# A triangular inverse kept in two orientations: one product a level and a 32x32 block transpose in place of two products

## The chip, the cores and the metric

The kernel runs on one core of a Trainium2 chip. Its time is the time of one execution on the device in microseconds (us). Engines: PE is TensorE, DVE is VectorE, ACT is ScalarE, POOL is GpSimd, SP is SyncE, which issues the DMAs.

## The reference

Four transformer blocks over 256 tokens of width 1024, in fp32: a gated delta rule block and an MLA block, each with a SwiGLU feed-forward layer, and then two blocks whose mixer joins RWKV-7, differential attention, a spatial gating unit and forgetting attention, each with a convolutional GLU layer. Two of these mixers need the inverse of a unit triangular matrix. In the delta rule it stands in the reference itself:

```
a = where(strict, einsum("bhncd,bhnjd->bhncj", k_beta, k) * decay, 0.0)
t_inv = triangular_solve(eye + a, broadcast_to(eye, a.shape), left_side=True, lower=True)
u = einsum("bhncj,bhnjv->bhncv", t_inv, v_beta)
```

RWKV-7 is written as a scan over tokens, where each step changes the state by a product with itself; the kernel computes it for blocks of 128 tokens, and that form needs the same kind of inverse:

```
sa = einsum('bhvk,bhk->bhv', state, -kk_t)
state = state * w_t[:, :, None, :] + sa[..., None] * b_t[:, :, None, :] + v_t[..., None] * k_t[:, :, None, :]
```

## The kernel before

The program writes each part of the model as one generator per engine (`delta_t`, `delta_v`, `delta_a` and `delta_p` for the delta rule on PE, DVE, ACT and POOL; `inv_t`, `inv_v`, `inv_a` and `inv_p` for RWKV's inverse). Each generator yields the name of its next step. A plan puts all steps of all parts into one list, and every engine then issues its own instructions in that order; there is no other scheduling. `weave` builds the list: a part has a start and a distance between its steps, and all steps are sorted by that place. In the delta rule's stretch the weight matmuls of the projections are 0.5 apart, each of them 12 matmuls of 128x256 columns (L552 to L554 in turn: the weights are split into a high and a low part, and a product is three matmuls). The rest is placed between them, so that PE has projections to do while another engine works for the inversion. The split of the weights is made by ACT (L532) and DVE (L540) or POOL (L548).

The delta rule treats 16 heads in four groups (`sg` 0 to 3, so four inversions), with two groups in work at a time. RWKV has one inversion in each of its two layers. An inversion holds eight 128x128 matrices, as four diagonal 32x32 blocks each: a tile of 128 partitions x 8 x 32 numbers. The helper `tiles` (L560) multiplies such tiles block by block, 32 matmuls of 32x32 for one product. The blocks are inverted by doubling: at the start X0 = I - A0, where A0 holds the elements below the diagonal of the 2x2 blocks. Then level l = 1 to 4 takes P_l, the part of A that joins blocks of that size (POOL, L1352 in the delta rule, L2918 in RWKV), and computes G = P_l X on PE, then I - G on DVE (L1221, L2870), and then the new X as a product with it. A matmul takes its left operand transposed, so each level needs X and X transposed (XT), and both are kept:

- before the levels a product with the identity makes XT of X0 (step `XT0` on PE, evicted by ACT, L1291; in RWKV `("X", 0)`, L2897),
- at each level PE computes the new XT and then the new X, two products in one step (`("XT", l)`, in RWKV `("X", l)`); DVE copies the first from PSUM (L1224, L2873), ACT the second (L1295, L2901).

In RWKV the two names are exchanged, since there A is transposed. After level 4 the 32x32 blocks are joined into 64x64 and 128x128 (steps 5 and 6), and these are left as they are.

Names of the rest that stands near: L972 and L565 are broadcasts and transposes on PE, L1093 spreads the decay of a later group, L1217 computes X0, L1347 and L1371 on POOL mask the scores and split the output of an earlier group. In the second half of the model L2462 spreads the forgetting gates, L2416 masks them on DVE after ACT's L2433; L2576 and L2577 compute RWKV's 128x128 score matrices, which DVE masks at L2680; L2048 belongs to the spatial gating, L2201 and L2211 to differential attention.

Of the kernel before, what the change touches and what calls it, by code (L numbers as in the profile page):

```python
# [199 lines left out]
class Issue:  # L200


    def __init__(self, e, kind):
# [8 lines left out]
        if kind == "v":  # L212
            self.stt, self.rec, self.red, self.scan = e.scalar_tensor_tensor, e.reciprocal, e.tensor_reduce, e.tensor_tensor_scan

# [123 lines left out]
def build_program(nc, A, out):  # L338
    ctx = ExitStack()
    with ctx:  # L340
# [738 lines left out]
        def delta_t(pe, sg):  # L1079
# [108 lines left out]
        def delta_v(ve, sg):  # L1188
# [23 lines left out]
            V64 = all8(psum[4 + 2 * p])  # L1212
# [4 lines left out]
            ve.tt(Xc, col8("cI"), Sc, OP.subtract).then_inc(*S.v((sg, "X", 0)))  # L1217
            for l in range(1, 5):
# [4 lines left out]
                ve.wait_ge(*S.t[sg, "XT", l])  # L1223
                ve.cp(XTc, hi8).then_inc(*S.v((sg, "XT", l)))  # L1224
# [45 lines left out]
        def delta_a(ac, sg):  # L1270
# [12 lines left out]
            hi8, V8, W8, W64 = all8(psum[4 + 2 * p][:, 256:512]), all8(psum[5 + 2 * p][:, 0:256]), all8(psum[5 + 2 * p][:, 256:512]), all8(psum[5 + 2 * p])  # L1283
# [1529 lines left out]
        def inv_t(pe, l):  # L2813
# [3 lines left out]
            yield "X", 0  # L2817
            pe.wait_ge(*S.v["XT", 0])
            pe.wait_ge(*S.a["T", 1])
            tiles(pe, hi8, at8(XTc8), col8("cI"), DIAG).then_inc(*S.t(("X", 0)))  # L2820
            for lv in range(1, 5):
                yield "Y", lv
                pe.wait_ge(*S.p["P", lv])
                pe.wait_ge(*(S.a["X", 0] if lv == 1 else S.v["X", lv - 1]))
                tiles(pe, lo8, at8(P8[lv - 1]), Xc8, DIAG).then_inc(*S.t(("Y", lv)))
                yield "X", lv
                pe.wait_ge(*S.v["Y", lv])
                pe.wait_ge(*(S.a["gg"] if lv == 1 else S.a["XT", lv - 1]))
                tiles(pe, hi8, at8(XTc8), Sc8, DIAG).then_inc(*S.t(("X", lv)))
# [24 lines left out]
        def inv_v(ve, l):  # L2854
# [11 lines left out]
            ve.tt(XTc8, col8("cI"), Sc8, OP.subtract).then_inc(*S.v(("XT", 0)))  # L2866
            for lv in range(1, 5):
# [4 lines left out]
                ve.wait_ge(*S.t["X", lv])  # L2872
                ve.cp(Xc8, hi8).then_inc(*S.v(("X", lv)))  # L2873
# [14 lines left out]
        def inv_a(ac, l):  # L2888
# [6 lines left out]
            yield "Xv", 0  # L2895
            ac.wait_ge(*S.t["X", 0])
            ac.act(Xc8, hi8, ACT.Copy).then_inc(*S.a(("X", 0)))  # L2897
            for lv in range(1, 5):
                yield "XTv", lv
                ac.wait_ge(*S.t["XT", lv])  # L2900
# [28 lines left out]
        def rw_steps(l):  # L2929
# [3 lines left out]
            out_ += [[("M", 0, 0), ("M", 0, 1)], [("Mv", 0, 0), ("Mv", 0, 1)], ["Ac", ("M", 1, 0)], ["XT0", ("P", 1), ("M", 1, 1), ("Mv", 1, 0)], [("X", 0), ("Xv", 0), ("Mv", 1, 1)]]  # L2933
# [479 lines left out]
```

## Time and profile before

| | us |
|---|---|
| three runs | 1637.96, 1626.87, 1632.53 |
| their median | 1632.53 |
| the profiled execution's span, first to last instruction | 1632.8 |

The profiled execution's time outside its span is not listed. How it is read: a line of the page gives an engine's busy time, its share of the span and its number of instructions. "PEclk" is the clock that TensorE was granted, 1.00 being 2.4 GHz. Delta rule's stretch: about 100 to 335 us. RWKV's two inversions: about 945 to 990 us and 1325 to 1370 us.

### The profile page before, as it was taken

The page shows a single profiled execution, that of the slowest core. Times are in us where ns is not written, and L with a number is a line of the kernel's source. Part 1 is how long each engine was busy: PE and PEld are TensorE (multiplying, and loading weights), DVE is VectorE, ACT ScalarE, POOL GpSimd, SP SyncE. Part 2 cuts the span into 40 slices and gives each one's busy share as a digit, 9 for nine tenths or more (in the row PEclk, how much of TensorE's full clock was granted, in tenths as well). Part 3 has the DMA queues.
Part 4 walks back from the last instruction along what each step waited for, and adds up shares of the span by engine and source line. Part 5 has one row for each costly group of instructions (what it writes and reads, how often), then busy time and mean ns, then how long its engine had stood idle before and what let it go on. Part 6 is the DMA issues. An engine that isn't in the chain of part 4 may idle for free.

```text
span 1632.8 us, 35394 instructions
## 1 busy us (share of the span) xinstructions
PE 1537.7 (94%) x15328; PEld 1394.5 (85%) x15328; DVE 1084.3 (66%) x1795; ACT 881.5 (54%) x1452; POOL 394.8 (24%) x271
## 2 busy tenths in 40 slices
PE   6999998999999988999999888999999988999999
PEld 6888897879998787899988777899988777799987
DVE  5664464357779777587997756776747665676664
ACT  7554573346444555644446655566645664566652
POOL 0143353232443100154322230012210131012220
PEclk9999998899999999999999999999999997999999
DMA  7322220346888534498863302555542310455550
GB/s 283 104 104 80 80 104 30 131 155 252 331 331 350 187 135 155 178 350 317 335 253 139 129 3 79 207 206 181 181 157 89 130 53 28 182 179 177 185 181 26
DMA packets 40188, 275.90 MB, mean 169 GB/s; under 512 B 4576, under 2 KB 4832, under 8 KB 8672
## 3 DMA queue, kind: packets, MB, share of 16 engines
q1 hardware_dynamic: 40032, 273.63, 45.3%
q8 instruction: 121, 1.98, 0.5%
q14 instruction: 35, 0.29, 0.1%
HBM read 272.57 MB, written 1.05 MB: 168 GB/s over the span
## 4 chain that ended last, share of the span: by engine, by line
PE 78%; DVE 9%; ACT 7%; issue 3%; DMA 1%; POOL 1%; ACTq 0%; SPq 0%; POOLq 0%
PE ps L552 21%; PE ps L553 21%; PE ps L554 21%; PE ps L560 4%; DVE wl L540 3%; PE ps L565 2%; ACT wh L532 2%; DMA ring<-in_ws 1%; PE ps L2201 1%; DVE hTl L709 1%; PE ps L972 1%; ACT ps L771 1%; PE ps L1093 0%; POOL hTl L715 0%; PE ps L2987 0%
## 5 line engine op out<-in xcount | busy, mean ns | idle before, releaser
L540 DVE TENSOR_TENSOR wl<-ring,wh 128x1024 fp32r<-128x1024 f32 (+5 forms) x376 | 472.4, 1264 | 304.5 <-ACT wh L532 302.5
L532 ACT ACTIVATE wh<-ring 128x1024 fp32r<-128x1024 f32 (+4 forms) x428 | 436.8, 1027 | 415.5 <-PE ps L554 409.6
L552 PE MATMUL ps<-hTh,wh 128*128 128x256 f32 (+1 forms) x1912 | 550.8, 288 | 7.7 <-DVE hTl L709 3.5
L554 PE MATMUL ps<-hTh,wl 128*128 128x256 f32 (+1 forms) x1912 | 544.0, 285 | 2.4 <-issue 2.4
L553 PE MATMUL ps<-hTl,wh 128*128 128x256 f32 (+1 forms) x1912 | 542.7, 284 | 0.0
L552 PEld LDWEIGHTS ps<-hTh,wh 128*128 128x128 f32 (+1 forms) x1912 | 364.7, 191 | 15.9 <-DVE wl L540 5.8
L554 PEld LDWEIGHTS ps<-hTh,wl 128*128 128x128 f32 (+1 forms) x1912 | 362.0, 189 | 2.7 <-issue 2.6
L553 PEld LDWEIGHTS ps<-hTl,wh 128*128 128x128 f32 (+1 forms) x1912 | 363.8, 190 | 0.2
L548 POOL TENSOR_TENSOR wl<-ring,wh 128x1024 fp32r<-128x1024 f32 x52 | 143.7, 2763 | 361.5 <-ACT wh L532 361.5
L1500 DVE SCALAR_TENSOR_TENSOR arena<-arena 128x1024 f32<-128x1024 f32 x96 | 164.9, 1735 | 0.0
L552 PE MATMUL ps<-wh,acts 128*128 128x512 f32 x366 | 145.2, 397 | 0.8 <-DVE wl L540 0.8
L553 PE MATMUL ps<-wl,acts 128*128 128x512 f32 x366 | 145.1, 396 | 0.0
L554 PE MATMUL ps<-wh,acts 128*128 128x512 f32 x366 | 145.0, 396 | 0.0
L552 PE MATMUL ps<-wh,hTh 128*128 128x512 f32 (+4 forms) x288 | 110.5, 384 | 10.1 <-DVE arena L1981 9.5
L554 PE MATMUL ps<-wh,hTl 128*128 128x512 f32 (+4 forms) x288 | 105.8, 367 | 0.0
L553 PE MATMUL ps<-wl,hTh 128*128 128x512 f32 (+4 forms) x288 | 105.8, 367 | 0.0
L560 PEld LDWEIGHTS ps<-arena 32*32 32x32 f32 x4960 | 58.9, 109 | 29.7 <-issue 24.6
L560 PE MATMUL ps<-arena 32*32 32x32 f32 x4960 | 67.5, 198 | 17.5 <-issue 17.2
L552 PEld LDWEIGHTS ps<-wh,acts 128*128 128x128 f32 x366 | 68.9, 188 | 17.5 <-DVE wl L540 1.0
L554 PEld LDWEIGHTS ps<-wh,acts 128*128 128x128 f32 x366 | 68.9, 188 | 16.8
L553 PEld LDWEIGHTS ps<-wl,acts 128*128 128x128 f32 x366 | 68.9, 188 | 16.5
L565 PE MATMUL ps<-cst,arena 128*128 128x128 f32 x344 | 58.6, 292 | 24.5 <-DVE arena L697 13.9
(469 smaller groups left out, 2122.5 us busy)
## 6 DMA issues: line engine op xcount, KB each, us to landing
ring<-in_ws SPq DMA_DIRECT2D x197, 1024.0 KB, 5.1
arena<-in_ws SPq DMA_DIRECT2D x48, 1024.0 KB, 7.9
ring<-in_ws SPq DMA_DIRECT2D x5, 768.0 KB, 4.4
ring<-in_ws SPq DMA_DIRECT2D x4, 512.0 KB, 4.0
ring<-in_ws SPq DMA_DIRECT2D x2, 780.0 KB, 4.1
rowt<-in_rowp SPq DMA_DIRECT2D x2, 610.0 KB, 5.1
x_sb<-in_x SPq DMA_DIRECT2D x2, 512.0 KB, 4.3
arena<-in_rowp SPq DMA_DIRECT2D x2, 512.0 KB, 6.3
```

The lines of the kernel that those rows point to most:

```text
L532: ac.act(unit_hl(u)[0], unit_src(u), ACT.Copy).then_inc(*W.a(("hi", u)))
L540: ve.tt(l, unit_src(u), h, OP.subtract).then_inc(*W.v(("lo", u)))
L548: po.tt(l, unit_src(u), h, OP.subtract).then_inc(*W.p(("lo", u)))
L552: pe.mm(o_, lh, rh, start=start, stop=False)
L553: pe.mm(o_, lh, rl, start=False, stop=False)
L554: return pe.mm(o_, ll, rh, start=False, stop=stop)
L560: m = pe.mm(o_[c:c + w, j, :], lhs(j)[r:r + w], rhs[r:r + w, j, :], start=True, stop=True)
L565: return pe.transpose(o_, i_, C["ident"][0:k, 0:k])
L709: ve.tt(hTl[:, k, :], f, hTh[:, k, :], OP.subtract).then_inc(*N.v((n, "l", k)))
L771: ac.act(piece(banks, t, n), x3[:, t, cols_of(t, n)], ACT.Square, accum_out=small[:, 4 + 2 * t + n:5 + 2 * t + n]).then_inc(*St.a(("sq" if ...
L972: m = pe.mm(qn_bank(i)[:, 256 * j:256 * j + 256], bc(C["ident"][0:16, f:f + 1], [16, 128]), rT[0:16, :], start=True, stop=True)
L1500: ve.stt(w_, w_, 1.0, cond, OP.mult, OP.mult, accum_out=modc[:, c0:c0 + 1]).then_inc(*AD.v((l, "m", i)))
```

## The change

At each level of both inversions PE computes one product instead of two. DVE no longer copies the other one out of PSUM: it reads the product that is there and writes its 32x32 blocks transposed (`transpose`, here `turn`). ACT copies the product itself, as before, but after DVE has read it. The product with the identity ahead of the levels goes as well, with its eviction on ACT: DVE transposes X0 from SBUF. The step `XT0` (in RWKV `("X", 0)`) is thereby gone from the tables, and the place from which the denser distance of steps counts is set to the first `G` or `Y`. The core of the diff (RWKV's part is the same with the names X and XT exchanged):

```diff
+            self.turn = e.transpose
@@ delta_t
-            yield "XT0"
-            pe.wait_ge(*S.v[sg, "Q", 1])
-            pe.wait_ge(*S.v[sg, "X", 0])
-            tiles(pe, hi8, at8(Xc), col8("cI"), DIAG).then_inc(*S.t((sg, "XT", 0)))
             for l in range(1, 5):
                 yield "G", l
+                if l == 1:
+                    pe.wait_ge(*S.v[sg, "Q", 1])
                 pe.wait_ge(*S.p[sg, "P", l])
-                pe.wait_ge(*(S.a[sg, "XT", 0] if l == 1 else S.v[sg, "XT", l - 1]))
+                pe.wait_ge(*S.v[sg, "XT", l - 1])
                 tiles(pe, lo8, at8(P[l - 1]), XTc, DIAG).then_inc(*S.t((sg, "G", l)))
-                yield "XT", l
+                yield "X", l
                 pe.wait_ge(*S.v[sg, "G", l])
                 if l > 1:
                     pe.wait_ge(*S.a[sg, "X", l - 1])
-                tiles(pe, hi8, at8(Xc), Sc, DIAG).then_inc(*S.t((sg, "XT", l)))
                 tiles(pe, V8, at8(Sc), Xc, DIAG).then_inc(*S.t((sg, "X", l)))
@@ delta_v
             ve.tt(Xc, col8("cI"), Sc, OP.subtract).then_inc(*S.v((sg, "X", 0)))
+            ve.wait_ge(*S.v[sg, "X", 0])
+            ve.turn(XTc, Xc).then_inc(*S.v((sg, "XT", 0)))
...
                 yield "XTv", l
-                ve.wait_ge(*S.t[sg, "XT", l])
-                ve.cp(XTc, hi8).then_inc(*S.v((sg, "XT", l)))
+                ve.wait_ge(*S.t[sg, "X", l])
+                ve.turn(XTc, V8).then_inc(*S.v((sg, "XT", l)))
@@ delta_a
-            yield "XT0v"
-            ac.wait_ge(*S.t[sg, "XT", 0])
-            ac.act(XTc, hi8, ACT.Copy).then_inc(*S.a((sg, "XT", 0)))
             for l in range(1, 5):
                 yield "Xv", l
-                ac.wait_ge(*S.t[sg, "X", l])
+                ac.wait_ge(*S.v[sg, "XT", l])
                 ac.act(Xc, V8, ACT.Copy).then_inc(*S.a((sg, "X", l)))
@@ delta_steps
-            out_ = [["decay", "d"], ["abs"], ["kk", "mask"], ["A", "mask2"], ["Ac", "Q"], ["X0", ("P", 1)], ["XT0", "XT0v"]]
+            out_ = [["decay", "d"], ["abs"], ["kk", "mask"], ["A", "mask2"], ["Ac", "Q"], ["X0", ("P", 1)]]
             for l in range(1, 5):
-                out_ += [[("G", l), ("Gv", l)] + ([("P", l + 1)] if l < 4 else []), [("XT", l), ("XTv", l), ("Xv", l)]]
+                out_ += [[("G", l), ("Gv", l)] + ([("P", l + 1)] if l < 4 else []), [("X", l), ("XTv", l), ("Xv", l)]]
@@ the place where the denser steps begin, delta rule and RWKV
-        dcut = [0] + [next(i for i, x in enumerate(delta_steps(0)) if ("e0", k) in x) for k in ("XT0", "VN0", ("sq", 1))] + [len(delta_steps(0))]
+        dcut = [0] + [next(i for i, x in enumerate(delta_steps(0)) if ("e0", k) in x) for k in (("G", 1), "VN0", ("sq", 1))] + [len(delta_steps(0))]
-            cut = [0] + [next(i for i, x in enumerate(rws) if k in x) for k in ((f"rw{l}", ("M", 0, 0)), (f"ri{l}", ("X", 0)), (f"rw{l}", ("av", 1)))] + [len(rws)]
+            cut = [0] + [next(i for i, x in enumerate(rws) if k in x) for k in ((f"rw{l}", ("M", 0, 0)), (f"ri{l}", ("Y", 1)), (f"rw{l}", ("av", 1)))] + [len(rws)]
```

The tables move steps against each other. Three places show it; the line numbers of the changed program are its own (L553 to L555 there are L552 to L554 here, L561 is `tiles`).

PE, in the first RWKV inversion, around its first level. L560 is `tiles`, L565 transposes inputs for the score matrices. Before:

```order
L553 MATMUL ps<-wl,hTh 128x512
L554 MATMUL ps<-wh,hTl 128x512
L560 MATMUL ps<-arena 32x32 x32
L565 MATMUL ps<-cst,arena 128x128 x4
L560 MATMUL ps<-arena 32x32 x64
L2201 MATMUL ps<-arena 128x128 x2
L2576 MATMUL ps<-ring 128x2x64
```

With the change:

```order
L554 MATMUL ps<-wl,hTh 128x512
L555 MATMUL ps<-wh,hTl 128x512
L566 MATMUL ps<-cst,arena 128x128 x4
L561 MATMUL ps<-arena 32x32 x64
L2198 MATMUL ps<-arena 128x128 x2
L2573 MATMUL ps<-ring 128x2x64
```

The x64 before was the two products of level 1; now it is Y1 and the one product of level 1, and the four transposes that stood between Y1 and it come ahead of both.

DVE, in the same inversion, around level 2. L2870 (now L2866) evicts Y, L2873 is the copy of the second product, which becomes the transpose, and L2680 (now L2677) masks the score matrices. Before:

```order
L2870 TENSOR_TENSOR arena<-cst,ps 128x256
L2416 TENSOR_TENSOR arena<-ps,cst 128x2x2x128
L2157 TENSOR_REDUCE small<-ps 128x2
L2041 TENSOR_REDUCE small<-ring 128x2
L2043 TENSOR_SCALAR small<-small 128x2
L2873 COPY arena<-ps 128x256
L2416 TENSOR_TENSOR arena<-ps,cst 128x2x2x128
L2048 TENSOR_SCALAR ring<-ring,small 128x256
L2680 TENSOR_TENSOR arena<-ps,cst 128x512 x2
```

With the change:

```order
L2413 TENSOR_TENSOR arena<-ps,cst 128x2x2x128
L2866 TENSOR_TENSOR arena<-cst,ps 128x256
L2154 TENSOR_REDUCE small<-ps 128x2
L2038 TENSOR_REDUCE small<-ring 128x2
L2040 TENSOR_SCALAR small<-small 128x2
L2413 TENSOR_TENSOR arena<-ps,cst 128x2x2x128
L2045 TENSOR_SCALAR ring<-ring,small 128x256
L2869 STREAM_TRANSPOSE arena<-ps 128x256
L2045 TENSOR_SCALAR ring<-ring,small 128x256
L2677 TENSOR_TENSOR arena<-ps,cst 128x512 x2
```

The transpose stands behind the second L2416 (now L2413), and it and both halves of L2048 (now L2045) are ahead of L2680. On PE the product of level 2 now stands ahead of L2576, with L2211 and four L565.

POOL, at the third delta inversion. L1352 (now L1349) computes the P of an inversion, the first one P1; L1371 (now L1368) splits the output of the group before. Before:

```order
L1342 TENSOR_TENSOR arena<-arena,cst 128x512 x2
L1365 TENSOR_TENSOR arena<-arena,small 128x512
L1347 TENSOR_TENSOR arena<-arena,cst 128x512 x2
L1371 TENSOR_TENSOR arena_r<-arena,arena_r 128x4x128
L548 TENSOR_TENSOR wl<-ring,wh 128x1024
L1352 TENSOR_TENSOR arena<-arena,cst 128x256
L1371 TENSOR_TENSOR arena_r<-arena,arena_r 128x4x128
L1352 TENSOR_TENSOR arena<-arena,cst 128x256
```

With the change:

```order
L1339 TENSOR_TENSOR arena<-arena,cst 128x512 x2
L1362 TENSOR_TENSOR arena<-arena,small 128x512
L1344 TENSOR_TENSOR arena<-arena,cst 128x512 x2
L1368 TENSOR_TENSOR arena_r<-arena,arena_r 128x4x128 x2
L549 TENSOR_TENSOR wl<-ring,wh 128x1024
L1349 TENSOR_TENSOR arena<-arena,cst 128x256 x3
```

P1 now comes behind both L1371, and on PE the first G stands 12 projection matmuls further ahead.

## Rows read from the trace of the kernel before

**Rows 1.** The page, busy us, share and instructions of each engine

```profile
PE 1537.7 (94%) x15328; PEld 1394.5 (85%) x15328; DVE 1084.3 (66%) x1795; ACT 881.5 (54%) x1452; POOL 394.8 (24%) x271
```

**Rows 2.** Instructions of L560: ns min/median/max, first and last start, forms

```profile
L560 PE MATMUL ps<-arena x4960: 184/191/366, 109.5 to 1368.4; 32*32 32x32 f32 x195, 64*64 64x64 f32 x4
L560 PE MATMUL ps<-cst,arena x384: 184/191/258, 105.7 to 1333.9; 32*32 32x32 f32 x192
```

**Rows 3.** PE in time order, 105 to 115 us: start, us, instructions

```profile
105.73 0.75 PE L560 MATMUL ps<-cst,arena 32*32 32x32 f32 x64
106.41 1.12 PE L972 MATMUL ps<-arena,cst 16*128 16x256 f32 x4
...
112.85 1.31 PE L560 MATMUL ps<-arena 32*32 32x32 f32 x128
114.09 1.12 PE L972 MATMUL ps<-arena,cst 16*128 16x256 f32 x4
```

**Rows 4.** PE's waits over the span: us in total, times, longest

```profile
PE ps L560 <- issue: 17.2, 15, 2.2
...
PE ps L554 <- issue: 2.4, 1, 2.4
```

**Rows 5.** PE in time order, 258 to 263 us, idle before in brackets

```profile
258.03 0.39 PE L552 MATMUL ps<-hTh,wh 128*128 128x256 f32 x1
...
259.66 0.62 PE L560 MATMUL ps<-arena 32*32 32x32 f32 x48
262.49 0.90 PE L560 MATMUL ps<-arena 32*32 32x32 f32 x80 [2.20 <-issue]
```

**Rows 6.** Instruction queue: packets, MB, share; 260 to 284, then 1010 to 1100

```profile
q8 instruction: 7, 0.11, 1.9%
...
q8 instruction: 5, 0.08, 0.4%
```

**Rows 7.** Stretches: us, busy by engine (instructions), PEclk, DMA share, GB/s

```profile
130.00:135.00 5.00, 5.00 (x168) 4.67 (x155) 2.40 (x3) 0.50 (x3) 1.15 (x1) 0.66 0.03 7
...
260.00:270.00 10.00, 7.53 (x287) 6.71 (x272) 4.03 (x8) 4.09 (x6) 0.00 (x0) 0.83 0.02 6
280.00:295.00 15.00, 13.40 (x286) 12.60 (x287) 3.45 (x5) 3.30 (x6) 0.00 (x0) 0.66 0.04 7
...
1365.00:1385.00 20.00, 19.07 (x186) 17.09 (x185) 9.70 (x30) 7.53 (x25) 1.77 (x2) 0.66 0.16 54
...
100.00:335.00 235.00, 214.56 (x4845) 195.11 (x4844) 111.37 (x216) 109.07 (x180) 80.50 (x63) 0.93 0.24 88
```

**Rows 8.** DVE's instructions of three lines: ns min/median/max

```profile
L1224 DVE COPY arena<-ps x16: 411/425/425, 113.7 to 311.3; 128x256 f32<-128x256 f32 x16
...
L2870 DVE TENSOR_TENSOR arena<-cst,ps x8: 397/422/422, 955.6 to 1360.3; 128x256 f32<-128x256 f32 x8
...
L2406 DVE SCALAR_TENSOR_TENSOR small<-small x2: 167/167/167, 956.4 to 1337.3; 128x8 f32<-128x8 f32 x2
```

**Rows 9.** DVE's X0 and PE's first G, second inversion, time order

```profile
150.08 0.43 DVE L1217 TENSOR_TENSOR arena<-cst,arena 128x256 f32<-128x256 f32 x1
...
156.30 0.75 PE L560 MATMUL ps<-arena 32*32 32x32 f32 x64
```

**Rows 10.** PE and DVE in time order, first RWKV inversion

```profile
955.64 0.63 PE L565 MATMUL ps<-cst,arena 128*128 128x128 f32 x4
...
968.01 0.34 DVE L2048 TENSOR_SCALAR ring<-ring,small 128x256 f32<-128x256 f32 x1
969.01 0.79 PE L2576 MATMUL ps<-ring 128*128 128x128 f32 x2 [2.06 <-DVE arena L2680]
```

**Rows 11.** POOL in time order, third delta inversion

```profile
236.93 0.73 POOL L1352 TENSOR_TENSOR arena<-arena,cst 128x256 f32<-128x256 f32 x1
237.63 1.28 POOL L1371 TENSOR_TENSOR arena_r<-arena,arena_r 128x512 fp32r<-128x512 f32 x1
```

More of the change, by code:

```diff
@@ L1211, in delta_v @@
             lo8, hi8 = (all8(psum[4 + 2 * p][:, 256 * k:256 * k + 256]) for k in T2)
-            V64 = all8(psum[4 + 2 * p])
+            V8, V64 = all8(psum[5 + 2 * p][:, 0:256]), all8(psum[4 + 2 * p])
             yield "X0"
@@ L1282, in delta_a @@
             A, Ac, P, Xc, XTc, Sc, XW, Gn, XTw = inverse_of(p)
-            hi8, V8, W8, W64 = all8(psum[4 + 2 * p][:, 256:512]), all8(psum[5 + 2 * p][:, 0:256]), all8(psum[5 + 2 * p][:, 256:512]), all8(psum[5 + 2 * p])
+            V8, W8, W64 = all8(psum[5 + 2 * p][:, 0:256]), all8(psum[5 + 2 * p][:, 256:512]), all8(psum[5 + 2 * p])
             yield "Ac"
@@ L2816, in inv_t @@
             V64, W64 = (all8(psum[b]) for b in IB)
[L2817 to L2820, printed above, removed]
             for lv in range(1, 5):
                 yield "Y", lv
+                if lv == 1:
+                    pe.wait_ge(*S.a["T", 1])
                 pe.wait_ge(*S.p["P", lv])
-                pe.wait_ge(*(S.a["X", 0] if lv == 1 else S.v["X", lv - 1]))
+                pe.wait_ge(*S.v["X", lv - 1])
                 tiles(pe, lo8, at8(P8[lv - 1]), Xc8, DIAG).then_inc(*S.t(("Y", lv)))
-                yield "X", lv
+                yield "XT", lv
                 pe.wait_ge(*S.v["Y", lv])
                 pe.wait_ge(*(S.a["gg"] if lv == 1 else S.a["XT", lv - 1]))
-                tiles(pe, hi8, at8(XTc8), Sc8, DIAG).then_inc(*S.t(("X", lv)))
                 tiles(pe, V8, at8(Sc8), XTc8, DIAG).then_inc(*S.t(("XT", lv)))
@@ L2866, in inv_v @@
             ve.tt(XTc8, col8("cI"), Sc8, OP.subtract).then_inc(*S.v(("XT", 0)))
+            ve.wait_ge(*S.v["XT", 0])
+            ve.turn(Xc8, XTc8).then_inc(*S.v(("X", 0)))
             for lv in range(1, 5):
@@ L2871, in inv_v @@
                 yield "Xv", lv
-                ve.wait_ge(*S.t["X", lv])
-                ve.cp(Xc8, hi8).then_inc(*S.v(("X", lv)))
+                ve.wait_ge(*S.t["XT", lv])
+                ve.turn(Xc8, V8).then_inc(*S.v(("X", lv)))
             yield "Yv", 5
@@ L2894, in inv_a @@
                 ac.act(Ac8[quad(k)], BA8[quad(k), :, quad(k)], ACT.Copy).then_inc(*S.a("Ac"))
-            yield "Xv", 0
-            ac.wait_ge(*S.t["X", 0])
-            ac.act(Xc8, hi8, ACT.Copy).then_inc(*S.a(("X", 0)))
             for lv in range(1, 5):
                 yield "XTv", lv
-                ac.wait_ge(*S.t["XT", lv])
+                ac.wait_ge(*S.v["X", lv])
                 ac.act(XTc8, V8, ACT.Copy).then_inc(*S.a(("XT", lv)))
@@ L2932, in rw_steps @@
                     ["r", "bon", ("lo", "k")], [("T", 1), ("pad", "r")], [("Tv", 1)]]
-            out_ += [[("M", 0, 0), ("M", 0, 1)], [("Mv", 0, 0), ("Mv", 0, 1)], ["Ac", ("M", 1, 0)], ["XT0", ("P", 1), ("M", 1, 1), ("Mv", 1, 0)], [("X", 0), ("Xv", 0), ("Mv", 1, 1)]]
-            out_ += [[("Y", 1), ("Yv", 1), ("P", 2)], [("X", 1), ("Xv", 1), ("XTv", 1)], [("M", 2, 0), ("M", 2, 1)],
[3 rows of a table removed]
+            out_ += [[("M", 0, 0), ("M", 0, 1)], [("Mv", 0, 0), ("Mv", 0, 1)], ["Ac", ("M", 1, 0)], ["XT0", ("P", 1), ("M", 1, 1), ("Mv", 1, 0)], [("Mv", 1, 1)]]
+            out_ += [[("Y", 1), ("Yv", 1), ("P", 2)], [("XT", 1), ("Xv", 1), ("XTv", 1)], [("M", 2, 0), ("M", 2, 1)],
[3 rows of a table added]
             out_ += [[("av", 1)], [("SA", 0), ("SAv", 0)], ["H", "Hv"], ["kH", ("y", 0), "rhs"], [("N0", 0), ("SA", 1), ("SAv", 1)], [("N1", 0), ("y", 1)], [("N2", 0)], [("N0", 1)], [("N1", 1)], [("N2", 1)], ["end"]]
```

6 rows, old and new, of the table out_ are left out of this document.

## The prediction

> **What bounds the kernel now.** The page's first line comes first: TensorE has a matmul in flight 94% of the 1632.8 us span [rows 1], and the program gives it one fixed order. So I ask of each removed piece only whether TensorE issues it and whether TensorE would then wait for something else. Next come the records of the helper `tiles` (L560), which both inversions use. There are 5344 of them [rows 2]. Every 32x32 fp32 matmul leaves two, so a product of 32 matmuls shows as x64. The order of time then prices a product, the list of waits shows what else happens inside these products, and a table of stretches shows the granted clock behind them.
>
> The span is the profile's own account of this execution. What lies around it is not listed; the span is 0.3 us from the median of the three runs, 1632.53, so I set the sum against 1632.8. The three runs spread over 11 us, 0.7%.
>
> **What is removed from TensorE.** There are six inversions, four in the delta rule and two in RWKV. Each loses its first transposing product and one of two products in each of four levels: 6 x 5 x 32 = 960 matmuls, 1920 of the 5344 records.
>
> The first product starts at 105.73 and the next work at 106.41, so it holds TensorE 0.68 us [rows 3]; six make 4.1 us. A pair of products holds it from 112.85 to 114.09, 1.24 us [rows 3]; a single one at 0.68 us leaves 0.56 us, and 24 levels make 13.4 us. Together **-17.5 us**, all on the engine that sets the end, 9 ns a record.
>
> The Trainium skill, TensorEngine Tiling (Array Packing), section Instruction Overhead, gives a small matmul a floor of about 60 cycles, 25 ns at full clock; as an estimate by that page the 1920 records would be worth 48 us. The trace does not agree, since four tiles overlap and a record costs 9 to 11 ns; the sum above keeps the rows.
>
> **The stalls inside the products.** TensorE stands still with "issue" as releaser 15 times within L560 for 17.2 us, and once at L554 for 2.4 us [rows 4]. Nothing in the program releases these. One falls after 48 of 128 records and lasts 2.20 us [rows 5]. I read it as the next instructions not being there yet. Between 260 and 284 us, where the products stand densely, the instruction queue moved 7 packets in 24 us, one per 3.4 us; in the 90 us from 1010 on it moved 5 [rows 6]. 0.11 MB over 7 is 16 KB, about 128 records with their weight loads if an instruction takes 64 bytes. A pair of products uses that up in 1.24 us, so two dense groups outrun a supply of one packet per 3.4 us. Afterwards a level has 128 records instead of 192, never more than 64 on end but for one place below, with 12 wide matmuls between, 1.6 us from 258.03 to 259.66 [rows 5]. A packet then lasts some 2.8 to 3.5 us, close to the supply. I take two thirds of 19.6 us: **-13 us**; the bounds are 0 and -19.6.
>
> **The clock after a stall.** The granted clock is 0.66 over 130 to 135, 0.83 over 260 to 270, 0.66 over 280 to 295 and 0.66 over 1365 to 1385 [rows 7], so at times the lower of the two levels, 1.2 instead of 2.4 GHz. The second of these follows the stall just named, and I take all four to follow one. The time not granted is 1.7 + 1.7 + 5.1 + 6.8 = 15.3 us. Such stretches also follow waits for VectorE, and may move rather than go, so I take a third: **-5 us**; bounds 0 and -15.3.
>
> **What is added.** On VectorE 24 PSUM copies become transposes and six SBUF transposes are new; ScalarE loses six copies. No row shows a transpose. The lower bound is the copy of the same tile, 425 ns [rows 8]. The upper one is eight blocks handled one by one, each at the 167 ns of the smallest VectorE instruction [rows 8], 1.3 us. I take the copy, since tile, source and number of elements are the same. At the copy's length the transposes cost nothing: each ends about 0.5 us after its product, and in the delta rule the 12 wide matmuls stand before the next product. Less 0.2 us for the last matmul's end and the signals, that cover is gone at 1.4 us. The new SBUF transpose sits between X0 and the first G. In the second inversion X0 ends at 150.51 and G starts at 156.30 [rows 9], so 0.42 us fits. ScalarE's copy now waits for the transpose, but X is needed only after the next G and its eviction.
>
> **What is moved.** The step XT0 leaves the table, so the delta rule's later steps come half a unit earlier against the projections. Three places matter.
>
> In RWKV the products Y1 and XT1 now stand back to back, where four transposes of 0.63 us lay between them [rows 10]. XT1 needs the eviction of Y1, 0.42 us [rows 8] and 0.1 us of signalling: 0.5 us in each of two layers, **+1.0 us**.
>
> The wait of 2.06 us at L2576 for VectorE's L2680 [rows 10] gets XT2, L2211 and four L565 put ahead of it, over 1.3 us of work. VectorE in turn gets the transpose and one more L2048, 0.34 us [rows 10], ahead of L2680, 0.8 us in all. The wait shrinks by about 0.6 us in each layer: **-1.2 us**.
>
> In the third inversion P1 on GpSimd (L1352, 236.93) now stands behind both L1371, whose second takes 1.28 us [rows 11], while the first G comes 12 matmuls sooner: up to **+1.1 us**.
>
> Last, a faster TensorE catches up with others. By 156 us it has saved about 8 us (5 products, the stalls, the slow stretch), and the first G there had 5.4 us of slack after the new transpose [rows 9]. Part of what feeds X0 comes from TensorE and moves along, so I take 2 us, and the same once more for the third and fourth inversion: **+4 us**, bounds 0 and +8.
>
> **Sum**: -17.5 - 13 - 5 + 1.0 - 1.2 + 1.1 + 4 = -30.6, and 1632.8 - 30.6 = **1602 us**.
>
> **Rivals.** (1) *Only the matmuls go.* The issue stalls have another cause or appear elsewhere, the slow stretches stay. For it: stalls last while hardly any DMA runs (share 0.02 over 260 to 270 [rows 7]), so nothing seems to hold a packet up. Against: they sit almost all in L560. It gives 1632.8 - 17.5 - 0.2 + 1.1 = 1616, and up to 1620 with the late feeders. The Trainium skill, Runtime: NRT & Kernel Launch, section Instruction fetch mechanics, says the fetch is hidden because instructions issue slower than blocks arrive; no row shows the fetch itself waiting, so I leave this rival 20%.
>
> (2) *Everything comes back.* A level fits the supply, no stall is left, the clock stays high and nothing is late: -17.5 - 19.6 - 15.3 - 0.2 = -52.6, 1580 us; 12%. Against it: slow stretches exist without such stalls.
>
> (3) *Slower: the transpose is slow.* If VectorE needs well over the copy's time to turn 4-byte blocks, each level holds TensorE before the next product. It costs (d - 1.4 us) in about 20 levels. The other terms give back 30.6 us, so it decides from d = 2.9 us, almost seven copies; at d = 4 us it is 20 x 2.6 = +52 us, 1654 us. For it: no row of a transpose. Against it: even the upper bound of 1.3 us would be hidden. 4%.
>
> The forecast keeps 64%, with 1590 to 1612 as its own range.
>
> **The numbers.** Runs differ by 0.7%, so 1%, 16.3 us, is about what can be told from no change; it lies at 1616. Faster by more takes the forecast, rival 2 and about a third of rival 1: 0.82. Within 1%: the rest of rival 1 and a thin rim of the forecast, 0.14. Slower: 0.04. The range 1580 to 1619 takes in the forecast, most of rival 1 and part of rival 2.
>
> **What would show it.** Right: 3424 records of L560; issue stalls in it under 7 us; granted clock in the delta rule above the 0.93 of 100 to 335 us [rows 7]; transposes near 0.42 us; Y1 and XT1 with 0.5 us between. Wrong: transposes over 1.4 us with L560 waiting for VectorE, stalls as long as before (rival 1), or new waits for L1352, L1217 or the ScalarE copies above 8 us.

## The result and the profile after

The changed kernel takes 1630.21 us (median of 20 runs, 1624.26 to 1634.36), the kernel before 1637.51 us in the same comparison (20 runs, 1626.87 to 1645.03). The ratio is 0.9958, interval 0.9943 to 0.9973: 7 us faster where 31 were forecast, and outside the forecast range.

From the page, engines and chain, of the changed kernel:

```profile
span 1632.5 us, 31548 instructions
PE 1533.6 (94%) x13408; PEld 1392.0 (85%) x13408; DVE 1095.8 (67%) x1801; ACT 877.1 (54%) x1446; POOL 396.2 (24%) x271
...
PE 78%; DVE 10%; ACT 8%; issue 2%; POOL 1%; DMA 1%; ACTq 0%; SPq 0%; DVEq 0%
```

1920 TensorE records fewer than before [rows 1], yet TensorE is busy only 4 us less. The cores' view has the span and the mean granted clock:

```profile
core 0: 1632.5 us, clock 0.960
```

And three stretches of it; columns are length, busy time and instructions of PE, its weight loads, DVE, ACT and POOL, then the granted clock, DMA share and GB/s:

```profile
103.00:322.00 219.00, 196.44 (x3549) 178.71 (x3550) 110.36 (x218) 102.78 (x172) 77.82 (x62) 0.94 0.25 89
917.00:996.00 79.00, 67.17 (x888) 58.18 (x887) 44.93 (x104) 38.29 (x91) 21.78 (x21) 0.72 0.09 28
974.00:995.00 21.00, 20.60 (x183) 18.44 (x175) 9.62 (x28) 7.91 (x26) 3.08 (x3) 0.52 0.15 51
```

The kernel before had a mean clock of 0.973 in its profiled execution. Around the first RWKV inversion the clock is now 0.72, and for 21 us on end TensorE runs at 0.52, nearly all of it at the lower level. The waits of TensorE between 103 and 322 us (line that waited, what released it, us in total, times, longest), which answer to [rows 4]:

```profile
PE ps L561 <- DVE arena L1221: 5.8, 5, 2.2
PE ps L561 <- issue: 3.1, 1, 3.1
PE ps L553 <- issue: 2.9, 2, 1.8
PE ps L561 <- ACT arena L1300: 2.8, 1, 2.8
PE ps L1155 <- issue: 2.3, 1, 2.3
PE ps L1170 <- DVE arena L1247: 1.7, 1, 1.7
```

The waits marked issue fell from 21.0 us in the whole span to 8.3, but new waits stand beside them. And the longest of those marked issue, 3.1 us, is no stall for instructions. It stands ahead of the third inversion's first G, which also waits for P1 on GpSimd:

```profile
238.13 1.72 POOL L1349 TENSOR_TENSOR arena<-arena,cst 128x256 f32<-128x256 f32 x1
...
239.95 1.08 PE L561 MATMUL ps<-arena 32*32 32x32 f32 x64 [3.13 <-issue]
```

TensorE starts 0.1 us after P1 ends. The same holds in e1, e9, e11 and e15 below (0.05 to 0.10 us), and in e11 the profile itself names this line of GpSimd as the releaser. So at most 5.2 us are left as stalls for instructions, and P1 costs 3.1 us where the prediction had +1.1.

The first two of the other waits can be followed in the order of time. On VectorE, TensorE, and then ScalarE and TensorE:

```profile
134.25 2.17 DVE L541 TENSOR_TENSOR wl<-ring,wh 128x1024 fp32r<-128x1024 f32 x1 [4.90 <-ACT wh L533]
136.35 0.41 DVE L1221 TENSOR_TENSOR arena<-cst,ps 128x256 f32<-128x256 f32 x1
...
136.81 0.75 PE L561 MATMUL ps<-arena 32*32 32x32 f32 x64 [2.23 <-DVE arena L1221]
...
148.04 1.73 ACT L1288 ACTIVATE arena<-arena 32x256 f32<-32x256 f32 x4 [3.73 <-POOL arena L1344]
149.80 1.06 ACT L533 ACTIVATE wh<-ring 128x1024 fp32r<-128x1024 f32 x1
150.88 0.59 ACT L1300 ACTIVATE arena<-ps 64x512 f32<-64x512 f32 x1
...
151.61 1.94 PE L561 MATMUL ps<-arena 64*64 64x64 f32 x16 [2.77 <-ACT arena L1300]
```

The eviction L1221 takes 0.41 us but stands behind L541, the split of a weight tile that has nothing to do with the inversion. L1300, ScalarE's copy of the 64-wide blocks, likewise stands behind the next group's L1288 and behind a weight copy. In RWKV the wait that I forecast to shrink did (TensorE waits 0.3 us for the third mask), but the one for the fourth mask took its place:

```profile
964.76 1.97 PE L2581 MATMUL ps<-ring,arena 128*128 128x64 f32 x8 [2.97 <-DVE arena L2677]
```

Matching the same TensorE instructions in both traces gives the time by stage (my own reckoning from the profiled executions; "order kept" is experiment e4 below):

| stage (us of before) | before | changed | order kept |
|---|---|---|---|
| delta rule, 103 to 335 | 232.0 | 219.2 | 203.8 |
| idle TensorE in it, of it marked issue | 19.4, 15.6 | 22.5, 8.3 (3.1 of it P1) | 11.4, 2.4 |
| first RWKV inversion, 930 to 1000 | 70.0 | 79.5 | 68.7 |
| second, 1310 to 1425 | 115.0 | 118.5 | 115.6 |

The other stages agree within 1.6 us. The delta rule gained 13 us and RWKV lost 13, so the two profiled executions have the same span; the medians differ by 7.

**Clock and span of a run.** Each run lists its span and mean clock, and both vary. The extremes of before are spans of 1621.4 us at 0.975 and 1647.6 us at 0.959. Over all kernels here, within each kernel, 0.001 of clock goes with 1.1 us. I use this line to put the mean span of each kernel's runs to a clock of 0.968 and call that "at equal clock" (a span is 1.8 us shorter than the time of its run): before 1634.6 us (80 runs, median clock 0.969), changed 1622.1 (0.962). So at equal clock the change is worth 12.5 us, and by the line its lower clock takes some 8 of them back. This is a statistical line, not a mechanism: it does not say whether the clock made a run long or something else made both.

### The profile page after: what moved, and what is told of

Its sections match the earlier page's. It is cut to its first block, busy times and chain, and to the rows that moved or that the text cites. A ratio compares the mean times of both kernels' runs of the same rounds, so it can differ in the third digit from the quotient of the medians.

```text
span 1632.5 us, 31548 instructions
## 1 busy us (share of the span) xinstructions
PE 1533.6 (94%) x13408; PEld 1392.0 (85%) x13408; DVE 1095.8 (67%) x1801; ACT 877.1 (54%) x1446; POOL 396.2 (24%) x271
## 4 chain that ended last, share of the span: by engine, by line
PE 78%; DVE 10%; ACT 8%; issue 2%; POOL 1%; DMA 1%; ACTq 0%; SPq 0%; DVEq 0%
PE ps L553 22%; PE ps L554 21%; PE ps L555 21%; DVE wl L541 3%; PE ps L561 2%; ACT wh L533 2%; PE ps L566 2%; DVE ring L930 1%; PE ps L2198 1%; DMA ring<-in_ws 1%; DVE hTl L710 1%; PE ps L973 1%; ACT ps L772 1%; PE ps L2581 0%; PE ps L2025 0%
## 5 line engine op out<-in xcount | busy, mean ns | idle before, releaser
L541 DVE TENSOR_TENSOR wl<-ring,wh 128x1024 fp32r<-128x1024 f32 (+5 forms) x376 | 474.4, 1269 | 317.3 <-ACT wh L533 316.2
L553 PE MATMUL ps<-hTh,wh 128*128 128x256 f32 (+1 forms) x1912 | 551.6, 289 | 9.2 <-DVE hTl L710 3.5
L555 PE MATMUL ps<-hTh,wl 128*128 128x256 f32 (+1 forms) x1912 | 544.3, 285 | 0.0
L554 PE MATMUL ps<-hTl,wh 128*128 128x256 f32 (+1 forms) x1912 | 543.2, 284 | 0.0
L553 PEld LDWEIGHTS ps<-hTh,wh 128*128 128x128 f32 (+1 forms) x1912 | 365.5, 191 | 15.1 <-DVE wl L541 5.8
L554 PEld LDWEIGHTS ps<-hTl,wh 128*128 128x128 f32 (+1 forms) x1912 | 364.8, 191 | 1.9 <-issue 1.7
L555 PEld LDWEIGHTS ps<-hTh,wl 128*128 128x128 f32 (+1 forms) x1912 | 362.8, 190 | 0.1
L1497 DVE SCALAR_TENSOR_TENSOR arena<-arena 128x1024 f32<-128x1024 f32 x96 | 173.6, 1825 | 0.0
L554 PE MATMUL ps<-wl,acts 128*128 128x512 f32 x366 | 145.1, 396 | 0.0
L553 PE MATMUL ps<-wh,acts 128*128 128x512 f32 x366 | 145.1, 396 | 0.0
L555 PE MATMUL ps<-wh,acts 128*128 128x512 f32 x366 | 145.0, 396 | 0.0
L553 PE MATMUL ps<-wh,hTh 128*128 128x512 f32 (+4 forms) x288 | 110.4, 383 | 10.1 <-DVE arena L1978 9.5
L555 PE MATMUL ps<-wh,hTl 128*128 128x512 f32 (+4 forms) x288 | 106.0, 368 | 0.0
L554 PE MATMUL ps<-wl,hTh 128*128 128x512 f32 (+4 forms) x288 | 105.9, 368 | 0.0
L555 PEld LDWEIGHTS ps<-wh,acts 128*128 128x128 f32 x366 | 68.9, 188 | 16.8
L553 PEld LDWEIGHTS ps<-wh,acts 128*128 128x128 f32 x366 | 68.9, 188 | 16.5
L554 PEld LDWEIGHTS ps<-wl,acts 128*128 128x128 f32 x366 | 68.9, 188 | 16.5
L566 PEld LDWEIGHTS ps<-cst,arena 128*128 128x128 f32 x344 | 43.6, 151 | 37.7 <-DVE arena L698 8.2
L3060 DVE SCALAR_TENSOR_TENSOR arena<-ps,colt,arena 128x254 f32<-128x254 f32 (+1 forms) x176 | 72.4, 473 | 4.7 <-ACT arena L3029 4.7
```

The source lines that it names most:

```text
L541: ve.tt(l, unit_src(u), h, OP.subtract).then_inc(*W.v(("lo", u)))
L553: pe.mm(o_, lh, rh, start=start, stop=False)
L554: pe.mm(o_, lh, rl, start=False, stop=False)
L555: return pe.mm(o_, ll, rh, start=False, stop=stop)
L566: return pe.transpose(o_, i_, C["ident"][0:k, 0:k])
L1497: ve.stt(w_, w_, 1.0, cond, OP.mult, OP.mult, accum_out=modc[:, c0:c0 + 1]).then_inc(*AD.v((l, "m", i)))
```

## The experiments

Medians are of 5 to 12 runs each, those of before beside them 1632 to 1636 us. The intervals of the ratios are 0.2 to 0.5% to either side, so a difference of two medians is known to some 3 to 7 us.

**First set: one part alone, and the order.** I had seen the long slow stretches in RWKV and took them to be the price of the missing matmuls (theory A). e1 and e2 take the one half of the diff and leave the other. 

> The change in the four delta-rule inversions alone; the two RWKV inversions are those of before. Theory A (the delta rule gains 13 to 14 us by 335 us, and the RWKV inversions give it back, since with fewer matmuls TensorE is granted the lower clock over some 30 us in each): 13 to 14 us under before, ratio about 0.992, faster than the whole change. Theory B (the RWKV part saves its 5.8 us of matmuls and the 14 us of the delta rule are an accident of one execution): ratio 0.997 or above. By my prediction's terms the four inversions alone would give about -20 us, ratio 0.988.

Measured: 1626.5 us, ratio 0.9926 (0.9894 to 0.9958). 

> The change in the two RWKV inversions alone. Theory A: slower than before by 5 to 13 us, ratio 1.003 to 1.008, with granted clock of 0.5 over about 30 us near 975 or 1365 us or both. Theory B (the low stretches are chance): the ten products save 5.8 us, less 1.0 us for the pair that now stands back to back, ratio 0.997.

Measured: 1644.4 us, ratio 1.0035 (1.0010 to 1.0059), clock 0.960. The RWKV half alone makes the kernel slower, by 9 us as theory A had it, and with it goes the clock: 0.967 in e1, 0.960 in e2. e3 puts the products back unread:

```diff
+                if lv == 1: tiles(pe, hi8, at8(XTc8), col8("cI"), DIAG)
                 tiles(pe, lo8, at8(P8[lv - 1]), Xc8, DIAG).then_inc(*S.t(("Y", lv)))
...
+                tiles(pe, hi8, at8(XTc8), Sc8, DIAG)
                 tiles(pe, V8, at8(Sc8), XTc8, DIAG).then_inc(*S.t(("XT", lv)))
```

> The whole change, but in the two RWKV inversions the five removed products of each are issued again from the same operands at the place where they stood, and nobody reads their result; transposes and order stay as changed. So it has 320 more small matmuls than the changed kernel. Theory A (what the missing matmuls did for the granted clock): no low stretch of 30 us, and faster than the changed kernel by 3 to 8 us, in spite of 5.8 us more of matmul work. Theory C (order and waits on VectorE's transposes make the loss in RWKV): slower than the changed kernel by up to 5.8 us, the low stretches as long as with the change.

Measured: 1638.1 us, ratio 1.0009 (0.9980 to 1.0039), clock 0.9625; both low stretches of 30.7 us are still there. Theory A falls: the products back in their place do not bring the clock back. Theory C named the right side, with 8 us where it allowed 5.8. e4 leaves every computation as changed and restores only the places:

```diff
-            out_ = [..., ["Ac", "Q"], ["X0", ("P", 1)]]
+            out_ = [..., ["Ac", "Q"], ["X0", ("P", 1)], []]
-... for k in (("G", 1), "VN0", ("sq", 1))]
+... - (k == ("G", 1)) for k in (("G", 1), "VN0", ("sq", 1))]
-            cut = ... ((f"rw{l}", ("M", 0, 0)), (f"ri{l}", ("Y", 1)), ...
+            cut = ... ((f"rw{l}", ("M", 0, 0)), (f"rw{l}", ("Mv", 1, 1)), ...
```

> The whole change, but the step that fell out of the delta rule's table is kept as an empty one, and the RWKV table changes its pace where it did before, so that all other steps meet the projections as before. Theory D (half a unit's shift made the new waits of 2.2 and 2.8 us in the first inversion): these two waits fall to under 1 us each and the time is 3 to 5 us under the changed kernel's. Theory E (the removed matmuls were the cover of the same work on VectorE and ScalarE): waits of the same size, within 2 us of the changed kernel. On the RWKV clock: by theory A the low stretches stay.

Measured: **1608.0 us**, ratio 0.9818 (0.9785 to 0.9850), 22 us under the changed kernel by an empty step and a cut one entry earlier. Both theories on the order expected at most 5. Its cores' line, and three of its waits of TensorE:

```profile
core 0: 1604.7 us, clock 0.969
```

```profile
PE ps L1136 <- DVE arena L1232: 3.1, 1, 3.1
...
PE ps L1094 <- DVE arena L1268: 2.7, 2, 1.3
PE ps L561 <- issue: 2.4, 2, 1.7
```

The waits for L1221 are gone and L1300 holds it for 1.0 us. On VectorE the same split L541 now stands ahead of a transpose instead of an eviction, and the eviction that follows comes as soon as its product is there:

```profile
127.37 2.17 DVE L541 TENSOR_TENSOR wl<-ring,wh 128x1024 fp32r<-128x1024 f32 x1 [2.22 <-ACT wh L533]
129.46 0.43 DVE L1224 STREAM_TRANSPOSE arena<-ps 128x256 f32<-128x256 f32 x1
131.14 0.42 DVE L1221 TENSOR_TENSOR arena<-cst,ps 128x256 f32<-128x256 f32 x1 [1.24 <-PE ps L561]
```

**Second set: what the kept order is made of.** e5 has the change in the delta rule alone, e6 the RWKV part as in the changed kernel, both with the delta rule's order kept. 

> The change in the delta rule alone, with the dropped step kept as an empty one; RWKV as before. Theory D2 (the gain of 27 us with the kept order is made in the delta rule, and the order shift of half a unit cost the change some 15 us there): within 4 us of the run with the whole change and the order kept, 1608 us, so 1606 to 1612. Rival (half of that gain came from RWKV): 1616 or more.

Measured: 1612.4 us, ratio 0.9859 (0.9837 to 0.9882), at the upper end of theory D2's range and under the rival's 1616. Beside e1 (1626.5) the delta rule's order alone is worth 14 us. 

> The change with the dropped step kept as an empty one in the delta rule, RWKV exactly as in the changed kernel (its inner steps change pace one step later than before). Theory F (the moved RWKV steps cost TensorE clock): mean granted clock 0.960 to 0.963 where the run with both orders kept has 0.9665, 1612 to 1616 us. Theory G (the low clock there is chance, or comes with the delta rule's shift): clock 0.966, 1607 to 1609 us.

Measured: 1617.1 us, ratio 0.9893 (0.9873 to 0.9912), clock 0.965. That is 9 us over e4; at equal clock it is 6.7, so most of it is not clock: TensorE idles 5 us more in the two stretches (28.7 against 23.6 us). Theory F forecast 1612 to 1616 us with a clock of 0.960 to 0.963; the time came out 1 us above that, but the clock did not fall so far, and theory G's 1607 to 1609 is missed by more. e7 is e4 with the 30 products back, unread, as in e3 and likewise in the delta rule. 

> Both orders kept, and all 30 removed products issued again from the same operands where they stood, their results unread: TensorE has the instructions of before, the transposes are on VectorE. Theory H (the whole gain of the kept order is the matmuls and what hangs on their number): back to the kernel before within 3 us, 1632 to 1638. Rival I (part of the gain is the shorter chain, a transpose on VectorE for a product, an eviction and ScalarE's copy): 1615 to 1628.

Measured: 1644.6 us, ratio 1.0062 (1.0036 to 1.0088), slower than before, which neither theory allowed. e8 has one wide matmul in place of each of those products:

```diff
+                pe.mm(hi8, Xc.rearrange("p j n -> p (j n)")[:, 0:128], Sc, start=True, stop=True)
```

> Both orders kept, and for each of the 30 removed products one matmul of 128x128 by 256 columns, unread: TensorE's time comes back (30 x about 0.48 us, from L1151, two records of 0.24 us), the 960 small instructions do not. Theory J (some 10 us of the gain were stalls for want of instructions): 14 us over the run with the kept order, so 1620 to 1623, and 10 or more under the run with the small products back. Theory K (only TensorE's time counts): the same time as the run with the small products back, less 3 us.

Measured: 1616.0 us, ratio 0.9876 (0.9852 to 0.9899): 28.6 us under e7, as theory J has it, and only 8 over e4 where it had 14. All waits on issue of e7, and then that of e8:

```profile
PE ps L561 <- issue: 16.9, 16, 2.4
PE ps L554 <- issue: 2.5, 1, 2.5
PE ps L2577 <- issue: 0.7, 1, 0.7
```

```profile
PE ps L561 <- issue: 1.1, 3, 0.5
```

From e7 to e4, 960 small matmuls go and nothing else: **36.6 us**, 38 ns each. TensorE's time for a product stood at 0.56 to 0.68 us; taken out it is worth 1.2. The 30 wide matmuls, which hold TensorE 0.53 us each (from 112.34 to 112.87 us), cost 8 us. So most of the difference is not TensorE's time but the number of instructions: 20.1 us of issue stalls with the small ones, 1.1 with the wide. The traces also tie these stalls to the instruction queue. In the kernel before, all 18 waits marked issue end 2.2 to 2.8 us after one of its packets of 16 KB starts, and the 18 of e7 end 2.2 to 2.9 us after. For the stall that the prediction starts from, which ends at 262.49 [rows 5], the queue's packet starts at 260.12 and no other moves before TensorE resumes. The DMA view of 260 to 262.5 us, in 40 slices, and its instruction queue:

```profile
DMA  0900000000000000000000000000000000000000
...
q8 instruction: 1, 0.02, 2.3%
```

For the other three of the four longest the packet starts at 127.22, 279.30 and 301.57, and TensorE resumes at 129.63, 281.60 and 303.89. The Trainium skill, Runtime: NRT & Kernel Launch, section Instruction fetch mechanics, has the fetch hidden behind the engines' slower issue; these rows do not agree where some 128 small records stand on end.

**Third set: where the order costs.** e9 and e10 keep the empty step for some inversions:

```diff
-            out_ = [..., ["X0", ("P", 1)]]
+            out_ = [..., ["X0", ("P", 1)]] + ([[]] if sg in (0,) else [])      # e10: (2, 3)
...
```

> Order of before kept in RWKV and in the first delta inversion; the other three stand half a unit earlier, as in the changed kernel. By the stages of the traces the shift cost 8.5 us at the first inversion, 1.9 at the second and 4.9 at the third and fourth. Theory L (the cost belongs to the places where a step falls behind a slow VectorE or ScalarE instruction): some 7 us over the run with the whole order kept, 1613 to 1617. Rival M (the loss is one coupled slip that needs all four in place): 1620 or more, or no loss at all.

Measured: 1617.1 us, ratio 0.9891 (0.9850 to 0.9932). 

> The same, but kept in RWKV and in the third and fourth inversion, moved in the first and second. Theory L: some 10 us over the run with the whole order kept, 1616 to 1620. Rival M: as the run before, or no loss.

Measured: 1617.4 us, ratio 0.9897 (0.9865 to 0.9930). Both lie near theory L's ranges (e9 at the upper edge), which speaks for several local waits and against one coupled slip; e9's interval reaches from 1608 to 1621 us, so it does not tell the two sharply. e11 is the kernel before with its first transposing product put into the group of the first G. 

> The kernel before with all its products and copies, RWKV untouched; only the step of the first transposing product is put into the same place as the first G product behind it, so that all later delta steps stand half a unit earlier, as in the change. The two products now stand back to back, 4 x about 0.9 us for VectorE's and ScalarE's share. Theory N (the shift costs by itself): 12 to 20 us over before, 1647 to 1655. Rival O (it costs only once the removed products no longer cover the waits): 3 to 5 us over before, 1638 to 1641.

Measured: 1647.8 us, ratio 1.0098 (1.0062 to 1.0133), 15.6 over before; the shift costs by itself, all products in place (up to 3.6 of it, by the estimate recorded for this run, are the two products that now stand back to back). Its waits in the delta rule include the same one for the 64-wide copies (L1303 there), and the one for POOL that I had priced at 1.1:

```profile
PE ps L560 <- ACT arena L1303: 2.8, 1, 2.8
PE ps L560 <- POOL arena L1352: 2.4, 1, 2.4
```

The lists of steps show a regularity: with the kept order each G falls into the second half of a unit of projections and each X right behind a weight split; in the changed kernel it is the other way round in all 16 levels. e13 and e14 move the kept order by half a unit and by a whole one (the four `e` offsets plus 0.5 or 1.0). 

> The run with both orders kept, but every delta step half a unit later against the projections (four offsets of the table plus 0.5). Each unit of projections has one split of weights on VectorE ahead of its first half. With the order kept, the second product X of a level falls behind that split and G into the other half; here, as in the changed kernel, G and its eviction fall behind the split. Theory R (which half G falls into decides, earlier or later alike): 8 to 17 us over the kept order, 1616 to 1625. Rival S (it is being earlier that costs, since inputs are late): no loss, 1605 to 1610.

Measured: 1612.4 us, ratio 0.9883 (0.9838 to 0.9928). 

> The same by a whole unit: G stands in the same half as with the order kept. Theory R: 1604 to 1612, half a unit's loss gone again. A third way (any departure from the tuned offsets costs): more than the half unit did, 1620 or more.

Measured: 1614.2 us, ratio 0.9895 (0.9862 to 0.9929). The regularity is not the cause, or not much of it: half a unit late, with G behind the split as in the changed kernel, loses only 4 us, and a whole unit late 6, with the halves right. Theory R had 8 to 17 and then none. e15 is the changed kernel with its eviction put ahead of the split in VectorE's order:

```diff
         arrange()
+        for g in range(4):
+            for s in [("Gv", l) for l in range(1, 6)]:
+                i = ORDER.index((f"e{g}", s))
+                j = max(k for k in range(i) if ORDER[k][0] == "w" and isinstance(ORDER[k][1], int))
+                if i - j < 6:
+                    ORDER.insert(j, ORDER.pop(i))
```

> The changed kernel; on VectorE alone the eviction of G (and the one of G5) is put ahead of the weight split of 1.2 us that stands before it, in the 20 places where one does; no other engine's order changes. Theory R in its narrow form (the split ahead of the eviction is the whole of it): the waits for L1221 of 5.8 us go, and with the clock 6 to 10 us under the changed kernel, 1620 to 1624. Theory T (the split is needed there too: VectorE now waits for TensorE's G, and the split comes late): within 3 us of the changed kernel or slower.

Measured: 1626.4 us, ratio 0.9950 (0.9926 to 0.9974), 3.8 under the changed kernel. The intervals of the two ratios overlap; at equal clock the difference is 4.3 us. The waits for L1221 fall from 5.8 to 2.1 us, and a later one grows:

```profile
PE ps L1136 <- DVE arena L1232: 4.0, 2, 3.0
PE ps L561 <- issue: 2.1, 1, 2.1
PE ps L561 <- DVE arena L1221: 2.1, 3, 0.9
```

(The 2.1 us marked issue ahead of L561 is again P1, 0.1 us after it ends at 233.39.) So the split ahead of the eviction is about a quarter to a third of the 13 to 14 us that the delta rule's order costs. The rest is spread: P1 with 3.1 us, L1300 with 1.8 and L1247 with 1.7 more than with the order kept, and 2.8 us more of the other waits marked issue.

**Fourth set: the granted clock.** e12, e17 and e18 are e4 with unread products of the identity into a free piece of PSUM:

```diff
                     yield "M", i, t
+                    if (i, t) == (2, 0):      # e17: (3, 0); e18: both
+                        for _ in range(7):
+                            pe.mm(psum[4][:, 256:384], C["ident"], C["ident"], start=True, stop=True)
...
                 yield "av", t
+                if t == 0: ... the same, range(5)
```

> Both orders kept, and in each RWKV layer TensorE multiplies the identity by itself 7 times ahead of the score product M(2,0) and 5 times ahead of the first av product, 12 x 0.24 us, unread, where it waited 2.1 and 1.7 us for VectorE's mask. Theory P (the waits make the clock fall): granted clock 0.970 or more, and 5 to 15 us under the run with the kept order, 1593 to 1603. Rival Q (small products and narrow ones bring it down, not the waits): clock 0.965 to 0.968, 1608 to 1611.

Measured: **1595.6 us**, ratio 0.9777 (0.9740 to 0.9815), clock 0.9765. 

> As the run with unread matmuls of the identity, both orders kept; but the seven now stand ahead of M(3,0), whose wait of 2.1 us for VectorE they were meant for (they had been put ahead of M(2,0), which did not wait, and cost 1.7 us each layer). Theory P (filling the wait keeps the clock up): clock 0.976 or more and 2 to 5 us under that run, 1590 to 1594. Theory V (it is the added matmuls ahead of the sparse stretch, not the filled wait): clock back to 0.967 to 0.970, 1603 to 1608.

Measured: 1596.9 us, ratio 0.9744 (0.9696 to 0.9791), clock 0.977. 

> Seven ahead of M(2,0), seven ahead of M(3,0), five ahead of the first av product. Theory P: clock as in the run with both, 0.977 to 0.982, and the extra seven cost 3.4 us in all: 1590 to 1597. Theory V: the same as the run with M(2,0) and av, 1594 to 1598.

Measured: 1596.5 us, ratio 0.9748 (0.9708 to 0.9789), clock 0.9775. At equal clock the three stand at 1604.6 to 1605.3 and e4 at 1605.2: the gain of 11 to 12 us goes with the clock. The profiled executions show where: over RWKV's two stretches (901 to 970 and 1281 to 1397 us in e4, 906 to 975 and 1281 to 1397 in e17) the granted clock is 0.85 and 0.82 in e4 and 0.95 and 0.91 in e17. Which place the work has to have stays open. By the medians filling the wait, as in e17, was no better than working ahead of a product that didn't wait, as in e12; by the ratios to their own runs of before, 0.9744 and 0.9777, it was 5 us better, with intervals that overlap. Theory P has e17's clock right and misses its time of 1590 to 1594 by 3 us. The score products in the order of time on TensorE, of e4 where the lower clock is granted (0.63 us a pair) and then of e17 (0.39):

```profile
937.46 0.79 PE L2573 MATMUL ps<-ring 128*128 128x128 f32 x2 [2.06 <-DVE arena L2677]
938.04 0.63 PE L2574 MATMUL ps<-ring 128*128 128x128 f32 x2
```

```profile
942.79 0.49 PE L2576 MATMUL ps<-ring 128*128 128x128 f32 x2 [1.04 <-DVE arena L2683]
943.12 0.39 PE L2577 MATMUL ps<-ring 128*128 128x128 f32 x2
```

Before the first of them TensorE waited 2.06 us; in e17 it worked for about half of that time and waited 1.04. 

> The changed kernel with the same 7 and 5 unread matmuls of the identity in each RWKV layer, at M(2,0) and at the first av product. Theory P (work in or near the waits keeps the clock up): clock 0.970 or more where the changed kernel has 0.962, 8 to 12 us under it, 1618 to 1622. Rival U (here the wait in M(2,0) is gone, 0.3 us, so the seven cost 1.7 us a layer and the clock gains little): 1626 to 1632.

Measured: 1631.0 us, ratio 0.9978 (0.9955 to 1.0002), clock 0.9645 against 0.962. Rival U holds: the clock rises by 0.0025 only, and at equal clock e16 is 3.5 us slower than the changed kernel, the price of the added work. What helps the kept order by 12 us helps the changed one by nothing.

## Why the prediction was wrong

**The matmuls, the stalls and the clock behind them.** 3424 records of L561, as forecast. -17.5, -13 and -5 make -35.5 us; e7 to e4 measured -36.6 for removing exactly these products. The waits marked issue fell by 12.7 us in the changed kernel, and by 15.8 without the one that is P1's, where I had -13. This part of the sum holds, though split otherwise: at equal clock it is -33.9, so the clock had at most 2.7 us of it where I had 5. What stood as a reading in the prediction, that these stalls are instructions not there yet, is borne out by the packets above.

**The transposes.** 446 to 449 ns for 128x256 numbers, beside 425 for the copy [rows 8], from PSUM and from SBUF alike:

```profile
L1224 DVE STREAM_TRANSPOSE arena<-ps x16: 406/449/451, 110.4 to 296.2; 128x256 f32<-128x256 f32 x16
```

Their size was right and rival 3 far off. But e7 keeps TensorE's work and the order and is 9.4 us slower than before, where I had put nothing. About half goes with a lower clock (0.965); the other 4.5 us at equal clock stay open. ScalarE's copy now starts after the transpose, but no product of the inversions waits for that copy in e7's trace. Beside the profile of before, TensorE is busy 8.3 us longer there with the same 15328 records (1546.0 against 1537.7) and idle 1.4 us more.

**What is moved: the step that failed.** I priced the moved steps at +1.0, -1.2 and +1.1 us and the late feeders at +4, +4.9 in all. Measured: +9.2 for RWKV's order (e4 to e6) and +13.1 for the delta rule's (e6 to the changed kernel), **+22.3**. These are differences between samples of 6 and 20 runs, so how the 22 us divide between the two orders is known to some 3 to 5 us. Of the three places that I named, one came out as priced: XT1 waits 0.5 us for the eviction of Y1. The wait at the third mask shrank by 1.8 us, from 2.06 to 0.3, where I had 0.6, but the fourth took it back with 3.0. The third place was mis-sized: TensorE waits 3.1 us for P1 on GpSimd and not 1.1, since P1 took 1.72 us beside a split on VectorE and 0.73 in the row I had read [rows 11]. Above all, "the delta rule's later steps come half a unit earlier against the projections" moved every later step of four inversions on four queues, and I looked at three places in all. The waits for L1221, L1300, L1247 and the fourth mask come from the others. The bound of +8 on the feeders was taken from the slack at one product [rows 9]; nothing in it spoke of an eviction behind a weight split.

**The clock in RWKV.** I forecast a gain of 5 from slow stretches that would go. In the delta rule the clock is 0.94 over 103 to 322 us, just above the 0.93 named as the sign. In RWKV it fell from 0.90 to 0.72 in the profiled executions; over all runs the median went from 0.969 to 0.962, some 8 us by the line. So RWKV gave back more than the whole term of -5. e3 speaks against the missing products as its cause (0.9625 with them back), and e6 (0.965, beside 0.9665 in e4) that the order carries a part. What makes TensorE's clock fall there stays open.

**The sum**, in medians: +9.4 (e7), -36.6 (e4), +9.2 (e6), +13.1 (delta order) = -4.9, beside -7.3 measured; the medians of before differ by 2.3 between the comparisons. The time is on the other side of rival 1's 1616 to 1620, which I had given 20%: but its mechanism, that only the matmuls go, is not what happened.

## What to carry to other kernels

When an edit drops a step from a hand-timed plan, leave the step's place empty first and measure, and only then let the rest move: here the place was worth three times the edit's visible result. A shift is priced by listing, for every queue, what now stands ahead of each short instruction that TensorE waits for, not by the product that moved. Small matmuls cost by their number: before counting their TensorE time, look whether "issue" stands among the waits, and whether each such wait follows a packet of the instruction queue; one that does not may be a wait for another engine that the profile leaves unnamed.

## What the runs showed of the hardware

- 960 matmuls of 32x32 cost 38 ns each in dense stretches, stalls included (e7 to e4), and 30 wide ones 0.27 us each, less than they hold TensorE; their runs have the higher clock (0.9685 beside 0.9665).
- Every wait marked issue in the kernel before and in e7, 36 in all, ends 2.2 to 2.9 us after a packet of the instruction queue starts.
- TensorE work whose result nobody reads can make a kernel faster: 24 to 38 matmuls of the identity, under 10 us of work, went with a mean clock higher by 0.01 and took 11 to 12 us off the kept order (e12, e17, e18). By the line the whole gain is in the clock; on the changed kernel they gained nothing (e16).
- The mean clock of a run differs by 0.02 from run to run of one kernel, and most of its spread goes with it: standard deviation 5.5 us in the span of before, 2.6 about the line.
- GpSimd computes P 16 times in the kernel before and 16 times in the changed one (L1352, L1349). The five that start while VectorE runs a weight split take 1.70 to 1.72 us, the other 27 take 0.72 to 0.75. VectorE's split L541 took 2.17 us at 134.25 while GpSimd ran L1339 (two of 1.3 us from 132.82), beside a median of 1.22 us.

The fastest kernels here are e12, e17 and e18, 35 us under the changed kernel; without unread work it is e4, 22 us under.
